# Two sets of softmax and post-norm buffers, and the next block's norm issued between attention heads

**Profile.** How to read it: one execution, slowest core, us unless ns; L and a number is a source line. 1 busy time by engine, 2 the same in 40 slices (tenths; PEclk the granted TensorE clock), 3 DMA queues, 4 the chain that set the end, 5 groups by cost and what they waited for, 6 DMA issues and landing times.

```text
span 2789.5 us, 28834 instructions; the slowest of 8 cores (2769.9 to 2789.5 us)
## 1 busy us (share of the span) xinstructions
PE 1298.9 (47%) x8615; PEld 818.3 (29%) x8688; DVE 1444.2 (52%) x2760; ACT 505.6 (18%) x1180; POOL 151.6 (5%) x212
## 2 busy tenths in 40 slices
PE   0024433333343324251121814466454299599698
PEld 0024322233232323241120312222234155255344
DVE  1525959696969687877721611544421243343343
ACT  1212020202020202111121211222221111111111
POOL 0000000000000000000000100000021110110120
PEclk9977666666565757575555956787765599799799
DMA  4010000000000000000015062000068773374391
GB/s 54 4 34 0 16 0 16 1 15 1 16 0 16 1 16 1 1 1 1 8 30 131 32 113 61 0 1 0 1 102 141 121 96 56 60 92 60 61 126 46
DMA packets 114753, 106.77 MB, mean 38 GB/s; under 512 B 21020, under 2 KB 89148, under 8 KB 114585
## 3 DMA queue, kind: packets, MB, share of 16 engines
q0 software_dynamic: 86960, 71.31, 18.2%
q1 hardware_dynamic: 27641, 33.62, 4.1%
HBM read 165.00 MB, written 12.07 MB: 63 GB/s over the span
## 4 chain that ended last, share of the span: by engine, by line
PE 32%; DVE 32%; issue 13%; DMA 13%; ACT 7%; POOL 1%; DVEq 1%; SPq 0%; ACTq 0%; POOLq 0%
PE ps L299 14%; PE ps L308 9%; PE ps L631 5%; DMA arena<-ck 3%; DVE arena L1021 2%; DMA arena<-w_k 2%; DVE arena L321 1%; DVE arena L774 1%; DVE arena L757 1%; DVE arena L775 1%; DVE arena L292 1%; DVE arena L755 1%; DVE arena L777 1%; DVE arena L756 1%; DVE arena L759 1%
## 5 line engine op out<-in xcount | busy, mean ns | idle before, releaser
L299 PE MATMUL ps<-arena 128*128 128x256 bf16 (+2 forms) x3463 | 556.5, 328 | 336.9 <-ACT arena L697 250.2
L299 PEld LDWEIGHTS ps<-arena 128*128 128x128 bf16 x3504 | 338.6, 108 | 550.7 <-issue 361.6
L308 PE MATMUL ps<-arena 128*128 128x512 bf16 (+1 forms) x1262 | 290.9, 391 | 92.3 <-DMA arena<-w_out 40.2
L785 PE MATMUL ps<-arena 128*128 128x128 bf16 x512 | 61.0, 293 | 367.4 <-DVE arena L778 255.6
L308 PEld LDWEIGHTS ps<-arena 128*128 128x128 bf16 (+1 forms) x1292 | 129.5, 101 | 253.4 <-issue 113.1
L1132 DVE TENSOR_TENSOR arena<-ps,arena 128x512 f32<-128x512 f32 (+2 forms) x132 | 69.3, 525 | 173.8 <-ACT arena L1131 166.0
L785 PEld LDWEIGHTS ps<-arena 128*128 128x128 bf16 x512 | 47.1, 131 | 379.2 <-issue 379.0
L288 PE MATMUL ps<-arena 128*128 128x128 bf16 (+1 forms) x288 | 35.6, 303 | 211.7 <-DVE arena L283 211.7
L770 ACT ACTIVATE arena<-arena 128x4 f32<-128x4 f32 x64 | 13.3, 208 | 637.3 <-DVE arena L766 626.5
L631 PE MATMUL ps<-arena 128*128 128x256 bf16 (+1 forms) x1116 | 127.2, 280 | 0.0
L766 DVE TENSOR_TENSOR_SCAN arena<-arena 128x128 f32<-128x128 f32 x256 | 118.6, 463 | 0.1
(11 more groups left out here) (198 smaller groups left out, 1895.1 us busy)
## 6 DMA issues: line engine op xcount, KB each, us to landing
arena<-w_gate POOLq DMA_DIRECT2D x33, 512.0 KB, 7.0
arena<-w_up POOLq DMA_DIRECT2D x33, 512.0 KB, 9.0
arena<-xp SPq DMA_DIRECT2D x16, 512.0 KB, 4.0
arena<-xp SPq DMA_DIRECT2D x4, 2048.0 KB, 34.1
arena<-ck POOLq DMA_DIRECT2D x16, 512.0 KB, 10.0
arena<-cv POOLq DMA_DIRECT2D x16, 512.0 KB, 10.2
yp<-arena SPq DMA_DIRECT2D x16, 512.0 KB, 2.6
arena<-w_down POOLq DMA_DIRECT2D x2, 2816.0 KB, 20.6
```

The lines of the kernel that those rows point to most:

```text
L299: P.op("pe", lambda e, kt=kt: e.matmul(psb[b][:, 0:n], W3[:, kt, ncol0:ncol0 + 128], rhs3[:, kt, c0:c0 + n], start=(kt == 0), stop=(kt == ...
L308: P.op("pe", lambda e, kt=kt, b=b, h=h: e.matmul(psb[b][:n, :], lhs3[:, kt, c0:c0 + n], W3[:, kt, h * 512:(h + 1) * 512], start=(kt == 0), ...
L785: e.matmul(psb[b][:, off + j0:off + j0 + LCH], CwTv[:, ri, ti, :], hbfv[z][:, ri, j, :], start=first, stop=last),
```

**Old kernel.**

| | us |
|---|---|
| median of 2 runs (lowest to highest) | 2829.39 (2790.42 to 2868.36) |
| the profiled execution | 2791.52 |
| its span, slowest of 8 cores | 2789.5 |
| TensorE matmul busy | 1298.9 (47%) |
| VectorE busy | 1444.2 (52%) |
| ScalarE busy | 505.6 (18%) |
| setup, to the first projection of the mixer | about 208 |
| mixer output projection | about 88 |
| attention, prompt blocks | about 335 |

**Reference program.**

```python
def block(x, mem_k, mem_v, conv_buf, ssm_h0, norm_g, mix_w, attn_w, ffn_w):
    h = rms_norm(x, norm_g[0])
    m, conv_new, h_last = token_mixer(h, conv_buf, ssm_h0, *mix_w)
    x = x + rms_norm(m, norm_g[1])
    h = rms_norm(x, norm_g[2])
    x = x + rms_norm(mem_attend(h, mem_k, mem_v, *attn_w), norm_g[3])
    h = rms_norm(x, norm_g[4])
    x = x + rms_norm(swiglu(h, *ffn_w), norm_g[5])
    return x, conv_new, h_last

def mem_attend(h, mem_k, mem_v, w_q, w_o):      # 4 heads of 256, 256 memory tokens
    bsz, t, _ = h.shape
    q = (h @ w_q).reshape(bsz, t, N_MEM_HEADS, MEM_HEAD_DIM).astype(jnp.float32)
    s = jnp.einsum("bthd,bmhd->bhtm", q, mem_k.astype(jnp.float32)) * (MEM_HEAD_DIM ** -0.5)
    p = jax.nn.softmax(s, axis=-1)
    o = jnp.einsum("bhtm,bmhd->bthd", p, mem_v.astype(jnp.float32))
    return o.astype(h.dtype).reshape(bsz, t, D_MODEL) @ w_o
```

**Modification.** The post-norm takes its `ss2`, squares' scratch and `tmp` from two sets in turn, apart from the norm's `xn`, with keys for each set. The 124 diagonals get eight keys instead of one (four for each parity), and the convolution reads all eight. In attention, `hT`, `pT` and `rec` exist twice; a head's scores and exponentials are issued ahead of the finish of the head before, and one norm tile of the next block follows each head. The reciprocal of the prompt heads becomes a logarithm and an exponential on ScalarE. Two elementwise GpSimd instructions (128x512) on a scratch tile that is not read afterwards are added at the end of the setup. The sample heads keep the reciprocal.

```diff
--- before.py
+++ after.py
@@ -309,20 +309,22 @@
                                                                 W3[:, kt, h * 512:(h + 1) * 512],
                                                                 start=(kt == 0), stop=(kt == nkt - 1)),
                      reads=lkeys + [wkey], writes=[pk[b]])
-        ss2, junk, tmp = wk["ss2"], wk["junk"], wk["tmp"]
+        z = wk["pp"] = 1 - wk.get("pp", 0)
+        ss2, junk, tmp = wk["ss2"][z], wk["pjunk"][z], wk["tmp"][z]
+        ks, kj, kt_ = "ss2_%d" % z, "pjunk%d" % z, "tmp%d" % z
         P.op("act", lambda e: e.activation(junk[:n, 0:512], psb[b0][:n, :], AF.Square, accum_out=ss2[:n, 0:1]),
-             reads=[pk[b0], "xn"], writes=["xn", "ss2"])
+             reads=[pk[b0], kj, ks], writes=[kj, ks])
         P.op("act", lambda e: e.activation(junk[:n, 512:1024], psb[b1][:n, :], AF.Square, accum_out=ss2[:n, 1:2]),
-             reads=[pk[b1], "xn", "ss2"], writes=["xn", "ss2"])
+             reads=[pk[b1], kj, ks], writes=[kj, ks])
         P.op("dve", lambda e: e.tensor_tensor(ss2[:n, 2:3], ss2[:n, 0:1], ss2[:n, 1:2], ALU.add),
-             reads=["ss2"], writes=["ss2"])
-        rstd_from_ss(ss2[:, 2:3], n, 1.0 / D, RMS_EPS, "ss2")
+             reads=[ks], writes=[ks])
+        rstd_from_ss(ss2[:, 2:3], n, 1.0 / D, RMS_EPS, ks)
         for h, b in enumerate((b0, b1)):
             P.op("dve", lambda e, h=h, b=b: e.scalar_tensor_tensor(tmp[:n, h * 512:(h + 1) * 512], psb[b][:n, :],
                                                                     ss2[:n, 2:3], gbc[:n, h * 512:(h + 1) * 512],
                                                                     ALU.mult, ALU.mult),
-                 reads=[pk[b], "ss2", "gbc", "tmp"], writes=["tmp"])
-        P.op("dve", lambda e: e.tensor_tensor(xt, xt, tmp[:n, :], ALU.add), reads=["tmp", xkey], writes=[xkey])
+                 reads=[pk[b], ks, "gbc", kt_], writes=[kt_])
+        P.op("dve", lambda e: e.tensor_tensor(xt, xt, tmp[:n, :], ALU.add), reads=[kt_, xkey], writes=[xkey])
         if out_dram is not None:
             P.dma("sp", out_dram, xt, key=okey, reads=[xkey])
 
@@ -369,10 +371,10 @@
         for k in range(31):
             if (c * 31 + k) % 2 == 0:
                 P.op("dve", lambda e, c=c, k=k: e.tensor_scalar(diagv[:, c, k, :], idf, wdwv[:, c, k:k + 1], None, ALU.mult),
-                     reads=["idf", "wdw"], writes=["diag"])
+                     reads=["idf", "wdw"], writes=["diagA%d" % (k % 4)])
             else:
                 P.op("act", lambda e, c=c, k=k: e.activation(diagv[:, c, k, :], idf, AF.Copy, scale=wdwv[:, c, k:k + 1]),
-                     reads=["idf", "wdw"], writes=["diag"])
+                     reads=["idf", "wdw"], writes=["diagB%d" % (k % 4)])
 
     t16 = carve(16 * 16)
     tv = t16.rearrange("p (a t) -> p a t", a=16)
@@ -504,6 +506,8 @@
                                                                  psb[b].rearrange("p (j s) -> p j s", j=4), AF.Copy,
                                                                  scale=(1.0 if ri == 0 else -1.0)),
                  reads=[pk[b]], writes=["CwT"])
+    P.op("pool", lambda e: e.tensor_tensor(tb1[:, 0:512], tb1[:, 512:1024], tb1[:, 1024:1536], ALU.mult), reads=["tb1"], writes=["tb1"])
+    P.op("pool", lambda e: e.tensor_tensor(tb1[:, 0:512], tb1[:, 512:1024], tb1[:, 1024:1536], ALU.subtract), reads=["tb1"], writes=["tb1"])
     P.op("dve", lambda e: e.memset(Hst, 0.0), writes=["H"])
@@ -548,6 +552,8 @@
 
     P.op("dve", lambda e: e.memset(vext, 0.0), writes=["vext"])
 
+    DIAGK = ["diagA%d" % i for i in range(4)] + ["diagB%d" % i for i in range(4)]
+
     def front_steps(n, c0, sample, last, par, xtiles):
         ubfv, ufv = ubfv2[par], ufv2[par]
         hTl = hTv
@@ -630,7 +636,7 @@
                     rhs = vextsv[:, c, :, k:k + 4] if sample else vextv[:, c, k:k + n]
                     P.op("pe", lambda e, c=c, k=k, b=b, rhs=rhs: e.matmul(psb[b][:, 0:n], diagv[:, c, k, :], rhs,
                                                                           start=(k == 0), stop=(k == 30)),
-                         reads=["diag", "vexts" if sample else "vext"], writes=[pk[b]])
+                         reads=DIAGK + ["vexts" if sample else "vext"], writes=[pk[b]])
                 st_["cv"].append(b)
 
         def conv_post():
@@ -929,7 +935,7 @@
     load_gbc(1)
     Wo1 = carve(8 * D, BF16); Wo1v = Wo1.rearrange("p (k n) -> p k n", k=8)
     load_w(Wo1v, w_out, 8, "Wout")
-    wk = dict(ss=carve(1), xn=carve(D, BF16), ss2=carve(4), tmp=carve(D)); wk["junk"] = wk["xn"]
+    wk = dict(ss=carve(1), xn=carve(D, BF16), ss2=[carve(4), carve(4)], tmp=[carve(D), carve(D)], pjunk=[carve(D, BF16), carve(D, BF16)]); wk["junk"] = wk["xn"]
     for q in range(4):
         P.dma("sp", xresv[:, q * 4:(q + 1) * 4, :], xp[q * 512:(q + 1) * 512, :].rearrange("(t p) n -> p t n", p=128),
               writes=["xr%d" % (q * 4 + i) for i in range(4)], key="k_xrq%d" % q)
@@ -947,7 +953,7 @@
     Wo = carve(8 * D, BF16); Wov = Wo.rearrange("p (k n) -> p k n", k=8)
     load_w(Wqv, w_q, 8, "Wq")
     load_w(Wov, w_o, 8, "Wo")
...
     kT = carve(8 * 256, BF16); kTv = kT.rearrange("p (k t) -> p k t", k=8)
     vb = carve(2 * D, BF16); vbv = vb.rearrange("p (m n) -> p m n", m=2)
     p2_mark = pos[0]
@@ -1000,38 +1006,67 @@
             P.op("act", lambda e, c=c, b=b: e.activation(qTv[:, c, 0:n], psb[b][:, 0:n], AF.Copy, scale=1.0 / 16.0),
                  reads=[pk[b], "qT"], writes=["qT"])
 
+    pT2 = [pT, carve(2 * 512, BF16)]
+    pTv2 = [x.rearrange("p (m t) -> p m t", m=2) for x in pT2]
+    rec2 = [rec, carve(512)]
+    hT2 = [hT, carve(8 * 512, BF16)]
+    hTv2 = [x.rearrange("p (k t) -> p k t", k=8) for x in hT2]
+
+    def norm_tile(blk, tl):
+        t_ = blk * 4 + tl
+        wk["xkeys"] = ["xr%d" % t_]; wk["hkeys"] = ["hTa%d" % (blk % 2)]
+        norm_to_hT(xresv[:, t_, :], 128, 1, hTv2[blk % 2], tl * 128, wk)
+
+    def q_proj2(n, hv, hk):
+        for c in range(8):
+            b = proj_fm(Wqv, 8, c * 128, hv, 0, n, [hk], "Wq")
+            P.op("act", lambda e, c=c, b=b: e.activation(qTv[:, c, 0:n], psb[b][:, 0:n], AF.Copy, scale=1.0 / 16.0),
+                 reads=[pk[b], "qT"], writes=["qT"])
+
+    def head_scores(h, z):
+        bs = [bank(), bank()]
+        for mc in range(2):
+            for dc in range(2):
+                P.op("pe", lambda e, h=h, mc=mc, dc=dc, b=bs[mc]: e.matmul(psb[b], kTv[:, 2 * h + dc, mc * 128:(mc + 1) * 128],
+                                                                           qTv[:, 2 * h + dc, :], start=(dc == 0), stop=(dc == 1)),
+                     reads=["kT", "qT"], writes=[pk[bs[mc]]])
+            P.op("act", lambda e, mc=mc, b=bs[mc], z=z: e.activation(pTv2[z][:, mc, :], psb[b], AF.Exp),
+                 reads=[pk[bs[mc]], "pT%d_%d" % (z, mc)], writes=["pT%d_%d" % (z, mc)])
+
+    def head_finish(h, z):
+        bc = bank()
+        for mc in range(2):
+            P.op("pe", lambda e, mc=mc, bc=bc, z=z: e.matmul(psb[bc], onesb, pTv2[z][:, mc, :], start=(mc == 0), stop=(mc == 1)),
+                 reads=["onesb", "pT%d_%d" % (z, mc)], writes=[pk[bc]])
+        P.op("act", lambda e, bc=bc, z=z: e.activation(rec2[z], psb[bc], AF.Ln), reads=[pk[bc], "rec%d" % z], writes=["rec%d" % z])
+        P.op("act", lambda e, z=z: e.activation(rec2[z], rec2[z], AF.Exp, scale=-1.0), reads=["rec%d" % z], writes=["rec%d" % z])
+        for dc in range(2):
+            bo = bank()
+            for mc in range(2):
+                P.op("pe", lambda e, h=h, mc=mc, dc=dc, bo=bo, z=z: e.matmul(psb[bo], vbv[:, mc, (2 * h + dc) * 128:(2 * h + dc + 1) * 128],
+                                                                             pTv2[z][:, mc, :], start=(mc == 0), stop=(mc == 1)),
+                     reads=["vb", "pT%d_%d" % (z, mc)], writes=[pk[bo]])
+            P.op("dve", lambda e, h=h, dc=dc, bo=bo, z=z: e.tensor_tensor(oTv[:, 2 * h + dc, :], psb[bo], rec2[z], ALU.mult),
+                 reads=[pk[bo], "rec%d" % z, "oT"], writes=["oT"])
+
+    for tl in range(4):
+        norm_tile(0, tl)
     for blk in range(4):
-        for tl in range(4):
-            t_ = blk * 4 + tl
-            wk["xkeys"] = ["xr%d" % t_]; wk["hkeys"] = ["hT"]
-            norm_to_hT(xresv[:, t_, :], 128, 1, hTv, tl * 128, wk)
-        q_proj(512)
+        q_proj2(512, hTv2[blk % 2], "hTa%d" % (blk % 2))
+        pend = None
         for h in range(4):
-            bs = [bank(), bank()]
-            for mc in range(2):
-                for dc in range(2):
-                    P.op("pe", lambda e, h=h, mc=mc, dc=dc, b=bs[mc]: e.matmul(psb[b], kTv[:, 2 * h + dc, mc * 128:(mc + 1) * 128],
-                                                                               qTv[:, 2 * h + dc, :], start=(dc == 0), stop=(dc == 1)),
-                         reads=["kT", "qT"], writes=[pk[bs[mc]]])
```

(27 more changed lines are left out.)

**Estimate beforehand.** Chains of waits between engines were taken to bound the kernel where the change acts. Diagonals 29, post-norm 7 and attention 64 sum to 100 us off 2791: 2692 us, range 2652 to 2742; faster by over 2% 0.86.

**Outcome.** The kernel now needs 3.6% less time.

| | before | after |
|---|---|---|
| median, us | 2788.88 (10 runs) | 2696.26 (11 runs) |
| ratio of undisturbed executions | | 0.9642 (95% interval 0.9626 to 0.9659) |
| span of the profiled execution, us | 2789.5 | 2686.4 |

The kernel is about 100 us faster (2790 x 0.0358). The ratio leaves out executions in which part of the chip ran at a lower granted clock; five of the eleven after were such, and they lift the median. Where the time went, by stages: the stages are cut at the first load of the prompt and the loads of `w_out`, `w_k`, `w_v` and `w_down` in each core's chain of waits; each number is the median of the eight cores, in us.

What follows compares the result with a forecast made beforehand.

Steps and rivals of the forecast that it cites:

- the softmax's reciprocal: Attention heads: 3.36 us a head leaves VectorE for a logarithm and an exponential on ScalarE, put at 0.6 us each.
- The FFN: FFN output: stays bound by TensorE, with no gain counted in the sum.
- The diagonals: Setup: with separate keys VectorE and ScalarE run at once, so about 56 us become some 27 us.
- The missing term: Setup's end onward: work behind the diagonals moves up some 29 us, counted in full, with no loss in the mixer.
- The post-norm over the mixer's tiles: Mixer's output: second scratch set removes the squares' wait; a tile goes from about 4.7 to 4.3 us, some 7 over 17.
- Attention: Prompt attention: a block goes from 82 to 64 us, 18 saved on three blocks and 10 on the last, 64 in all.
- The forecast chain of a head with a norm tile: Attention heads: 8 us a head with a norm tile in it, 35 us a block with the last finish.
- The norm between the heads: Attention: the norm goes between the heads, but TensorE's order still chains scores, softmax, norm and transposes.
- What would have made it slower: Attention: table reloads (41 us), heads with norms undoing 36, query projections at half clock (56): about 2852 us; slower 0.02.
- table loads between logarithm and exponential: Prompt heads: if each needs its own table, 32 reloads at 1.28 us add 41 us: 2733 us.
- query projections at half clock: Attention: the four query projections at half clock throughout, 4 x 14 us more; one of three conditions for ending slower.

**Why the prediction was right.**

The prediction was 2692 us, and about 2690 to 2696 us came out: the sum of 100 us was right, and each of its three terms came within some 3 us by stage; inside the terms some sizes were wrong and cancelled, so that the sum came out this close is in part luck. The main cause of the gain is that the softmax's reciprocal left VectorE: in the kernel before it took 3.36 us of the 5.26 us of a head and, with VectorE's other work, set the pace of the heads; a logarithm and an exponential on ScalarE, 0.60 and 0.63 us, took its place. Put alone into the kernel before, they took it from 2790 to about 2751 us (ratio 0.986, 0.9839 to 0.9882); with the reciprocal put back alone, the changed kernel took about 41 us more. There it is the length of the link that counts: a head with its norm takes 10.5 us with the reciprocal (3.37 us) in its chain and 8.4 with logarithm and exponential (0.61 and 0.64). That is two fifths of the 100 us, and 40 of the 67 us that the stage of values and attention won. The FFN, forecast to stay as it was, did (614.6 and 614.7 us).

- **The diagonals, 29 us forecast.** The setup became 31.4 us shorter, by a chain that was not quite the one forecast. The prediction let the diagonals fall from 56 to some 27 us, the sum of ScalarE's passes. They took 18.2 us on ScalarE, because nothing stands between its passes any more and they overlap; then the step behind them waited 6.97 us for a small load, `log_dt`, that had been hidden. The two errors nearly cancel (18.2 + 7.0 = 25.2 us).
- **The missing term.** The prediction carried the setup's gain through to the end. The mixer behind it became 4.7 us longer, and 5.9 us longer with the keys of the diagonals changed alone, which brought 10 to 30 us in the kernel's time where the setup won 31. The convolution's matmuls there ran at a lower granted clock (0.84 instead of 0.94 in the block compared) and took 4.5 of the 5.9 us. That is shown; why is open.
- **The post-norm over the mixer's tiles, 7 us forecast.** The stage won 8.5 us, and 10.4 us with the second scratch set alone. The wait of ScalarE's squares for VectorE fell from 73.4 to 27.2 us in all, and VectorE's work in order round GpSimd's power, as forecast, sets the tile's time now: 4.13 us, where 4.3 was forecast, after 4.70. In attention the second set alone brought 5.7 us more.
- **Attention, 64 us forecast.** On the slowest core of each trace the prompt blocks went from 314.3 to 248.1 us, 66.2 less, and the inner blocks from 82 to 83 us to 64.9, where 64 was forecast. The forecast chain of a head with a norm tile, 8 us, came to 8.2 on average. Two terms were mis-sized and cancelled: the first block won about 13 us and not 18, the last one about 17 and not 10 (heads 24.7 to 13.2 us, query projection 15.6 to 13.4 at a granted clock of 1.00 instead of 0.89, output and its post-norm 25.2 to 22).
- **The norm between the heads.** The prediction held that TensorE's order would keep scores, softmax, norm and transposes in one chain, and it does: heads with norm tiles take 36 us, heads without 13.2. The norm costs 22.8 us there, about what it costs alone. With the norm put back ahead of the projection the kernel took about 10 us more (ratios 0.9678 and 0.9642) and the stage of attention 12.8. The place saves some 4 us a block: about 2 because TensorE goes from output to query projection without a stop and runs the latter at a granted clock of 1.00 instead of 0.87 (matmuls busy for 13.3 us and not 15.8), and about 2 because heads with norms take 36 us where norm and heads apart take 24.4 and 13.2.
- **The second buffers of the heads.** With each head finished before the next one's scores, the stage of attention was 3.1 us longer, which is within the scatter of the cores, and the whole not clearly slower. TensorE waits for VectorE ahead of the norm's transposes in either order, 3 to 5 us each time.
- **What would have made it slower.** It rested on three things at once: table loads between logarithm and exponential, heads with norms that take as long as both parts before, and query projections at half clock. None came. Heads with norms took 36 us, both parts before 45.4. The trace has one table load of 1.28 us at the first exponential of the prompt attention, as before, and none at the 16 logarithms. The Trainium skill states this in "ScalarE: Activation LUTs", section "Table sets: the hidden batching unit": one set holds both functions, so the two cost one load. The trace agrees. A query projection of an inner block ran at a granted clock of 1.00.

In the stage of values and attention 40.3 us (reciprocal), 12.8 (place of the norm), 5.7 (post-norm) and 3.1 (order of the heads) make 61.9 of 67.2 us. The first and third were measured alone in the kernel before, the others by undoing them in the changed kernel, so the sum is a guide and the rest may lie in how they act together; it was not followed.

**What to carry to other kernels.**

When several waits are taken away at once, price the one long instruction that paces the loop first: in attention here 16 reciprocals of 3.36 us were worth 40 us, more than all the reordering and second buffers around them. Work put between two steps of a chain is hidden only if the engine that runs in order can go on without it; here the norm's transposes stood in TensorE's order and cost 22.8 us between the heads. A key that makes two engines alternate can cost more than the work: 62 pairs took 56 us where the two engines side by side need 18.2 and 12.4. What such a wait hides can become the next limit, as the load of `log_dt` did here, and a gain at the start need not reach the end: some 5 of the 31 us were lost in the mixer.

**What the runs showed of the hardware.**

- VectorE's reciprocal of 128x512 from PSUM took 3357 ns, its multiply of the same size 692 ns; ScalarE's logarithm took 598 and its exponential 629 ns. In the Trainium skill, "VectorE: DVE Perf Modes", section "First, the fixed hardware budget", the reciprocal is an iterative divide with a repeat count of 8; the trace shows 4.9 times the multiply, and no run here shows how it is made.
- The matmuls of the same convolution block took 14.6 us at a granted clock of 0.94 and 16.1 us at 0.84. All three kernels with the old keys had mixers of 1303 us (1302.8 to 1303.6, median of the cores), four with the new keys 1307.7 to 1309.5 us and a fifth 1305.3, so the earlier start of this long stage was not carried to its end in full. Single cores differ: two with the old keys took 1310 us, and some with the new ones 1302 to 1304.
- ScalarE's scaled copies of 128x128 took 386 ns each and, one behind the other, 18.2 us for 62, or 294 ns a pass: consecutive passes overlap by some 92 ns.
- The two loads of `log_dt`, 4 KB each, took 11.4 and 11.5 us one behind the other, and became the wait that ends the setup's first part.
